# Stick-breaking attention weights from sigmoids and a multiplying scan along keys, in place of softplus, triangular matmuls and an exponential

## What was changed

The logits are now computed with queries as rows and keys along the free axis, one block of 128 queries at a time by its 1 to 4 blocks of keys, the widest block first in each head. ScalarE makes sigmoid(-z) and sigmoid(z) from the bank; VectorE runs a multiplying scan backwards along the keys; GpSimd multiplies the two; TensorE transposes the product block by block, ScalarE copies it from bank 4, and TensorE multiplies with V, one 128-query block at a time. The sigmoids and the window's Ln and Exp need different tables of ScalarE, which are loaded at named places. The places of the stick steps go from 21 steps on 0 to 1 to 23 steps on 0 to 0.92. The copy of the output to a separate tile is gone.

```diff
-STICK_STEPS = 1 + 2 * (2 * TC + 1) + 1 + 1
+STICK_STEPS = 1 + 2 * (2 * TC + 2) + 1 + 1
-STICK_ORDER = [(half, j) for half in range(2) for j in reversed(range(TC))]
+STICK_ORDER = [(half, i) for half in range(2) for i in reversed(range(TC))]
...
-    return ((stick, STICK_STEPS, 0, 1), (window, WINDOW_STEPS, 0, 0.95),
+    return ((stick, STICK_STEPS, 0, 0.92), (window, WINDOW_STEPS, 0, 0.95),
...
+def seen_keys(i):
+    return (i + 1) * P
+def z_view(k, n, i):
+    return k.bank[2 + n % 2][:, 0:seen_keys(i)]
... (TensorE)
-            pe.matmul(z_view(k, j), k.zk[:, half, j * P:j * P + P], k.aq[:, j * P:T], start=True, stop=False)
+            if n >= 2:
+                pe.wait_ge(*act_done.at("stick_keep", *at, n - 2))
+            z = z_view(k, n, i)
+            pe.matmul(z, ch(k.aq, i), k.zk[:, half, 0:seen_keys(i)], start=True, stop=False)
+            pe.matmul(ch(z, i), k.id_b[:], k.mask_b[:, 0:P], start=False, stop=True).then_inc(*mark("z", *at, n))
-        def log_weights(n, half, s):
-            mm = pe.matmul(z_view(k, s), k.negs[:, 0, :], keys_view(k.sp_t, s), ...)
-                mm = pe.matmul(z_view(k, s)[:, P:], k.negs[:, 1, :], keys_view(k.sp_t, s + 1), ...)
+        def turned(n, i):
+            pe.wait_ge(*k.pool_done.at("stick_w", *at, n))
+            pe.wait_ge(*(act_done.at("stick_wT", *at, n - 1) if n > 0 else act_done.at("vt", *at)))
+            for s in range(i + 1):
+                mm = pe.transpose(ch(bank[4], s), ch(k.stick_w[:, n % 2], s), k.ident)
-            for s in range(TC):
-                mm = pe.matmul(bank[5][r, s * P:T], k.vt[:, s, r], keys_view(k.w_t, s), ...)
+            pe.wait_ge(*act_done.at("stick_wT", *at, n))
+            for s in range(i + 1):
+                mm = pe.matmul(bank[5][r, i * P:i * P + P], k.vt[:, s, r], ch(k.stick_wT[:, n % 2], s), ...)
+        for n in range(2 * TC + 2):
+            if n < 2 * TC:
+                logits(n, *STICK_ORDER[n])
+            yield
+            if n >= 2:
+                output(n - 2, *STICK_ORDER[n - 2])
+            if 1 <= n <= 2 * TC:
+                turned(n - 1, STICK_ORDER[n - 1][1])
+            yield
... (ScalarE)
-                act.activation(e, z_view(k, j), ACT.Abs).then_inc(*mark())
-                act.activation(e, e, ACT.Exp, scale=-1.0).then_inc(*mark())
-                act.activation(e, e, ACT.Ln, bias=1.0).then_inc(*mark("e", *at, n))
-                act.activation(keys_view(k.w_t, s), z_view(k, s), ACT.Exp).then_inc(*mark("weights", *at, n - 1))
+                act.activation(k.keep[:, n % 2, 0:seen_keys(i)], z, ACT.Sigmoid, scale=-1.0).then_inc(*mark())
+                act.activation(k.stick_w[:, n % 2, 0:seen_keys(i)], z, ACT.Sigmoid).then_inc(*mark("stick_keep", *at, n))
+                act.activation(k.stick_wT[:, (n - 1) % 2, 0:seen_keys(i)], bank[4][:, 0:seen_keys(i)], ACT.Copy)
-        act.activation(k.ao[:], bank[5][:], ACT.Copy).then_inc(*mark("att_o", *at))
+        act.activation(k.y_hi[:, pair, :], bank[5][:], ACT.Copy).then_inc(*mark("att_y", layer, pair))
... (ScalarE, window)
+        ln_exp_tables()
         act.wait_ge(*pe_done.at("wq_sum", *at))
         inverse_root(k.rstd[:], bank[6][:], 1.0 / 64, "wq_root", *at)
+        sigmoid_tables()
...
+            ln_exp_tables()
             act.wait_ge(*dve_done.at("max", *at, half))
... (the exponentials of the half)
+            if half == 0:
+                sigmoid_tables()
... (VectorE)
-                dve.scalar_tensor_tensor(keys_view(k.sp_t, j), z_view(k, j), 0.0, k.e_t[...], ALU.max, ALU.add)
-                    dve.tensor_tensor(keys_view(k.sp_t, s, P), keys_view(k.sp_t, s, P), keys_view(k.sp_t, s + 1), ALU.add)
+                dve.wait_ge(*act_done.at("stick_keep", *at, n))
+                dve.tensor_tensor_scan(k.kept[:, n % 2, T - seen_keys(i):T][:, ::-1], keep[:, ::-1],
+                                       k.zeros[:, 0:1].to_broadcast([P, seen_keys(i)]), 1.0, ALU.mult,
+                                       ALU.add).then_inc(*mark("kept", *at, n))
... (GpSimd)
+                pool.wait_ge(*dve_done.at("kept", layer, pair, n))
+                pool.tensor_tensor(w, w, k.kept[:, n % 2, T - seen_keys(i) + 1:T + 1],
+                                   ALU.mult).then_inc(*mark("stick_w", layer, pair, n))
```

More of the change, by code:

```diff
@@ L58 @@
 VEC, NVEC = vector_layout()
-CONST_W = (("ident", P), ("ones", P), ("halves", P), ("tri_le", P), ("neg_tri", P), ("neg_ones", P),
+CONST_W = (("ident", P), ("ones", P), ("halves", P), ("tri_le", P),
            ("levels", LEVELS * P), ("sb_mask", P), ("swa_mask", 3 * P), ("cos128", T), ("sin128", T),
@@ L283, in attention_memory @@
     take = arena.take
-    k.negs = take("negs", [P, 2, P])
+    k.kept, k.zeros = take("kept", [P, 2, T + 8]), take("zeros", [P, 8])
     k.id_b, k.mask_b = take("id_b", [P, P], BF16), take("mask_b", [P, 4 * P], BF16)
@@ L293, in attention_memory @@
     k.lands = [take(n, [P, T]) for n in ("land_q", "land_k", "land_v", "land_w")]
-    k.aq, k.ao = [take(n, [P, T]) for n in ("q", "o")]
+    k.aq = take("q", [P, T])
     k.vt = take("vt", [P, TC, P])
-    k.e_t = take("e_t", [P, 2, T])
-    k.sp_t, k.w_t = take("sp_t", [P, KEYS]), take("w_t", [P, KEYS])
+    k.stick_w, k.keep = take("stick_w", [P, 2, T]), take("keep", [P, 2, T])
+    k.stick_wT = take("stick_wT", [P, 2, T])
     k.wq, k.wo = [take(n, [P, T]) for n in ("wq", "wo")]
@@ L303, in attention_memory @@
     k.st = take("st", [P, 5, TC])
-    k.zk, k.zwk = take("zk", [P, 2, T]), take("zwk", [P, 2, T])
     arena.at = shared
@@ L307, in attention_memory @@
     k.m_hi, k.m_lo = take("m_hi", [P, KT, T], F32R), take("m_lo", [P, KT, T], F32R)
+    k.zk, k.zwk = take("zk", [P, 2, T]), take("zwk", [P, 2, T])
     arena.at = shared
@@ L351, in interleave @@
         assert next(steps, None) is None
-STICK_STEPS = 1 + 2 * (2 * TC + 1) + 1 + 1
+STICK_STEPS = 1 + 2 * (2 * TC + 2) + 1 + 1
 WINDOW_STEPS = 6 + 2 * 9 + 1
-STICK_ORDER = [(half, j) for half in range(2) for j in reversed(range(TC))]
-Z_BANK_OF = {2: 0, 4: 2, 5: 1, 6: 4, 7: 3}
+STICK_ORDER = [(half, i) for half in range(2) for i in reversed(range(TC))]
 def filling(fill, parts):
@@ L734, in stick, with logits @@
         if pair > 0:
-            pe.wait_ge(*act_done.at("att_o", layer, pair - 1))
+            pe.wait_ge(*act_done.at("stick_wT", layer, pair - 1, 2 * TC - 1))
         for c in range(TC):
-            mm = pe.transpose(ch(bank[5], c), ch(k.lands[2], c), k.ident)
+            mm = pe.transpose(ch(bank[4], c), ch(k.lands[2], c), k.ident)
         mm.then_inc(*mark("v_t", *at))
         yield
-        def logits(n, half, j):
+        def logits(n, half, i):
             if n == 0:
                 pe.wait_ge(*dve_done.at("qk", *at))
-            if n in Z_BANK_OF:
-                pe.wait_ge(*act_done.at("weights", *at, Z_BANK_OF[n]))
-            pe.matmul(z_view(k, j), k.zk[:, half, j * P:j * P + P], k.aq[:, j * P:T], start=True, stop=False)
-            pe.matmul(z_view(k, j)[:, 0:P], k.id_b[:], k.mask_b[:, 0:P], start=False,
-                      stop=True).then_inc(*mark("z", *at, n))
@@ L762, in output @@
-        def output(half):
-            r = slice(half * 64, half * 64 + 64)
-            pe.wait_ge(*act_done.at("weights", *at, half * TC + TC - 1))
-            for s in range(TC):
[L766 to L770, removed]
+            if n >= 2:
+                pe.wait_ge(*act_done.at("stick_keep", *at, n - 2))
+            z = z_view(k, n, i)
@@ new lines, in logits @@
+            pe.matmul(z, ch(k.aq, i), k.zk[:, half, 0:seen_keys(i)], start=True, stop=False)
[5 more added lines that the diff above has]
+                mm = pe.transpose(ch(bank[4], s), ch(k.stick_w[:, n % 2], s), k.ident)
+            mm.then_inc(*mark("stick_wT", *at, n))
@@ new lines, in output @@
+        def output(n, half, i):
+            r = slice(half * 64, half * 64 + 64)
+            if n == 0 and pair > 0:
+                pe.wait_ge(*dve_done.at("att_y", layer, pair - 1))
+            pe.wait_ge(*act_done.at("stick_wT", *at, n))
+            for s in range(i + 1):
+                mm = pe.matmul(bank[5][r, i * P:i * P + P], k.vt[:, s, r], ch(k.stick_wT[:, n % 2], s), start=s == 0,
+                               stop=s == i)
+            mm.then_inc(*mark("att_o", *at, n))
+        for n in range(2 * TC + 2):
@@ L773, in stick @@
             yield
[L774 to L777, removed]
+            if n >= 2:
+                output(n - 2, *STICK_ORDER[n - 2])
+            if 1 <= n <= 2 * TC:
+                turned(n - 1, STICK_ORDER[n - 1][1])
             yield
-        output(1).then_inc(*mark("att_o", *at))
         yield
@@ L901, in ln_exp_tables, with sigmoid_tables @@
         act.preload_act_table_set("natural_log_exp_and_others")
+    def sigmoid_tables():
+        act.preload_act_table_set("sigmoid_and_others")
     def inverse_root(dst, src, scale, *event):
@@ L1233, in act_program @@
```

(67 more changed lines are left out.)

## The program it belongs to

```
z = jnp.einsum('bqhd,bshd->bhqs', qb, kb).astype(jnp.float32) * scale
strict = s_idx < t_idx
log_keep = jnp.where(strict, -jax.nn.softplus(z), 0.0)
tail = lax.cumsum(log_keep, axis=3, reverse=True) - log_keep
w = jnp.where(strict, jnp.exp(jax.nn.log_sigmoid(z) + tail), 0.0)
outs.append(jnp.einsum('bhqs,bshd->bqhd', w.astype(v.dtype), vb))
```

## Baseline

| what | value |
|---|---|
| time, median of 3 runs | 2773.27 us (2772.57 to 2779.37) |
| span of the profiled execution | 2770.7 us |
| TensorE busy | 2717.8 us (98%) |
| TensorE share of the chain that ended last | 86% |
| VectorE busy | 1515.3 us (55%) |
| ScalarE busy | 1160.4 us (42%) |
| GpSimd busy | 114.2 us (4%), idle in the attention layers |
| softplus steps L1264, L1266, L1268, one of 128x128 | 0.26, 0.31, 0.31 us |
| softplus steps L1264, L1266, L1268, one of 128x512 | 0.61, 0.63, 0.63 us |
| L1818 on VectorE, 128x128 and 128x512 | 0.29 and 0.69 us |
| copy of a 128x512 bank by ScalarE, L1312 | 0.59 us |
| exponentials of one window half, L1302 and L1304 | 4 x (0.47 + 0.20) + 0.30 us |
| rotation of the window's queries, L1840 to L1846 | 4 x 0.68 + 2 x 0.69 us |
| GpSimd product or sum of two 128x512 tiles (L2009, L2030) | 1.49 and 1.46 us |
| one head pair, by the trace (1299 to 1475 us holds three) | 58.5 us |

### Its profile

One profiled execution on the slowest core, in us unless ns is written; L12 is line 12 of the kernel. 1 busy time (PEld: TensorE's weight loads), 2 busy tenths in 40 slices (PEclk: granted clock), 3 DMA queues, 4 the chain that ended last, 5 costly groups with the idle time before them and its releaser, 6 DMA issues.

```text
span 2770.7 us, 30662 instructions
## 1 busy us (share of the span) xinstructions
PE 2717.8 (98%) x12366; PEld 2189.4 (79%) x12366; DVE 1515.3 (55%) x2093; ACT 1160.4 (42%) x1734; POOL 114.2 (4%) x79
## 2 busy tenths in 40 slices
PE   8999999999999999999999999999999999999998
PEld 6888878888887888887666888888876668888887
DVE  5666657465787747477444454444554445544443
ACT  6444344243475424254545333322444553333322
POOL 2333110000010000000000000000000000000000
PEclk9999999999999999999999999999999999999999
DMA  4111113223322322222111222222221112222222
GB/s 171 53 58 58 50 59 106 94 91 107 107 99 91 111 93 99 99 99 91 46 38 47 91 98 93 99 98 92 99 77 38 46 46 99 92 99 96 99 94 76
DMA packets 66955, 235.64 MB, mean 85 GB/s; under 512 B 7552, under 2 KB 8320, under 8 KB 66816
## 3 DMA queue, kind: packets, MB, share of 16 engines
q1 hardware_dynamic: 63504, 228.58, 23.7%
q10 hardware_dynamic: 3312, 5.12, 0.6%
HBM read 231.57 MB, written 2.10 MB: 84 GB/s over the span
## 4 chain that ended last, share of the span: by engine, by line
PE 86%; ACT 6%; DVE 5%; issue 2%; POOL 1%; DMA 0%; SPq 0%; ACTq 0%; DVEq 0%
PE bank L412 25%; PE bank L414 25%; PE bank L413 25%; PE bank L766 1%; PE bank L827 1%; ACT w_hi_k L897 1%; PE bank L755 1%; PE bank L806 1%; PE bank L746 1%; DVE w_lo_k L1393 1%; PE bank L758 1%; POOL q_mix L2003 1%; PE bank L819 1%; PE bank L562 0%; DVE xr_lru L1691 0%
## 5 line engine op out<-in xcount | busy, mean ns | idle before, releaser
L412 PE MATMUL bank<-x_hi_k,w_hi_k 128*128 128x512 f32 x2152 | 873.8, 406 | 11.8 <-DVE x_lo_k L1400 10.9
L897 ACT ACTIVATE w_hi_k<-raw_k 128x1024 fp32r<-128x1024 f32 x431 | 454.4, 1058 | 962.4 <-PE bank L414 960.3
L414 PE MATMUL bank<-x_hi_k,w_lo_k 128*128 128x512 f32 x2152 | 842.5, 391 | 0.0
L413 PE MATMUL bank<-x_lo_k,w_hi_k 128*128 128x512 f32 x2152 | 841.1, 391 | 0.0
L1393 DVE TENSOR_TENSOR w_lo_k<-raw_k,w_hi_k 128x1024 fp32r<-128x1024 f32 x431 | 532.8, 1236 | 174.4 <-ACT w_hi_k L897 174.4
L412 PEld LDWEIGHTS bank<-x_hi_k,w_hi_k 128*128 128x128 f32 x2152 | 406.0, 189 | 110.2 <-issue 14.1
L414 PEld LDWEIGHTS bank<-x_hi_k,w_lo_k 128*128 128x128 f32 x2152 | 405.2, 188 | 86.2
L413 PEld LDWEIGHTS bank<-x_lo_k,w_hi_k 128*128 128x128 f32 x2152 | 406.3, 189 | 84.2 <-issue 4.1
L412 PE MATMUL bank<-y_hi_k,w_hi_k 128*128 128x512 f32 x1136 | 445.5, 392 | 4.5 <-DVE y_lo_k L1726 3.2
L414 PE MATMUL bank<-y_hi_k,w_lo_k 128*128 128x512 f32 x1136 | 442.7, 390 | 0.0
L413 PE MATMUL bank<-y_lo_k,w_hi_k 128*128 128x512 f32 x1136 | 442.6, 390 | 0.0
(11 more groups left out here) (316 smaller groups left out, 2516.4 us busy)
## 6 DMA issues: line engine op xcount, KB each, us to landing
raw_k<-wstream SPq DMA_DIRECT2D x431, 512.0 KB, 3.2
outT<-h_k ACTq DMA_DIRECT2D x8, 256.0 KB, 2.9
h_k<-xT SPq DMA_DIRECT2D x4, 256.0 KB, 8.4
h_k<-xT ACTq DMA_DIRECT2D x4, 256.0 KB, 7.8
decay_mix<-constants ACTq DMA_DIRECT2D x4, 256.0 KB, 2.6
levels_mix<-constants SPq DMA_DIRECT2D x1, 448.0 KB, 11.3
vec_k<-vectors SPq DMA_DIRECT2D x1, 282.5 KB, 10.0
cos_mix<-constants SPq DMA_DIRECT2D x1, 256.0 KB, 10.3
```

The lines of the kernel that those rows point to most:

```text
L412: pe.matmul(dst, wh, rh, start=start, stop=False)
L413: pe.matmul(dst, wh, rl, start=False, stop=False)
L414: return pe.matmul(dst, wl, rh, start=False, stop=stop)
L897: act.activation(k.w_hi[:, u % SPLIT, :], k.raw[:, u % RAW, :], ACT.Copy).then_inc(*hi_done.mark())
```

## Measured

The edit hardly moved the run time (+0.46%).

The changed kernel takes 2786.55 us (median of 4 runs, 2785.21 to 2787.14); the kernel before took 2773.36 us beside it. The ratio is 1.0046, with a 95% interval of 1.0032 to 1.006: slower by 13 us. The profiled execution spans 2785.7 us, 15.0 more than before.

A forecast was written before the change was run, and what follows sets the result against it. TensorE was taken to set the time in the attention layers; 3.4 us saved against 3.9 us of new waits in each of 8 pairs made it 4 us slower, 2777 us, between 2754 and 2798.

The forecast's parts named there:

- the side: Whole kernel: 4 us slower, within 0.3%; chances 0.30 faster, 0.36 same, 0.34 slower.
- saved work: TensorE's queue in the attention layers: net 3.4 us less in each of 8 pairs, 27 us in all.
- new waits: TensorE's added waits in each pair: 2.5 us at the rotation and 1.4 us at the probabilities' transposes, together 3.9 us.
- The work taken from TensorE: Each pair: log-sum products of 6.5 us and V products of 4.6 us go; transposes and short passes add 7.7 us.
- The start of a pair: VectorE's first stick step, now 3.7 us with table load, sigmoids and scan, makes the window queries' rotation end 2.5 us later.
- Where the wait fell: At a pair's start: TensorE's added wait is for the rotated window queries, which end about 2.5 us later.
- The first window half: Behind its exponentials, a table load, copies, wide sigmoids and a scan give 1.4 us of new wait at the probabilities' transposes.
- strongest case for a clearly slower time: Five-engine chain from logits to transposes stalls TensorE at every wide block, some 3 us more a pair, about 2800 us.
- The case with the loads hidden: ScalarE's idle time hides most of the table loads, giving about 2757 us; no chance of its own.

## Looking back

### Why the prediction held within its range, and which of its steps missed

The forecast was 2777 us, 4 us slower, with 2754 to 2798 as the range; measured were 2786.55 us, 13 us slower. The range and the side hold, the size is a third of the measured one. The sum set 27 us of saved work against 31 us of new waits; the runs give about 20 us saved against 33 lost to table loads. Both terms were off to the same side.

**The main cause.** Table loads of ScalarE made the kernel slower. The sigmoids and the window's Ln and Exp need different tables, and the change adds five loads of 1.28 us to each of eight head pairs, two of them at the pair's start. With all five left out (and exponentials of the same shape and length in place of the sigmoids) the kernel took 2753.3 us, 33 us less than the changed kernel and 20 us less than the one before. So the rest of the change was a gain of about 20 us, and the loads turned it into a loss of 13. With the two loads at a pair's start kept and the three later ones left out it took 2774.2 us: 21 us for the two, 12 us for the three.

**The work taken from TensorE.** The forecast had 3.4 us less in its queue for each pair, 27 us in all, from log-sum and V products of 6.5 + 4.6 us against 60 short passes at 0.129 us. Measured is about 19 us: the kernel without loads spans 18.9 us less than the kernel before, with 3.4 us more of waits and 3.3 us less of halved clock. Both sides of the term were mis-sized. In one pair of the changed kernel, by the starts of weight loads, 56 of the 60 took 8.7 us without their waits for other engines, 0.156 each and not 0.129, so all 60 some 9.4 us and not 7.7. Most groups of them begin with a gap of 0.2 to 0.4 us (L762 are passes of the V product, L753 transposes, L411 the next projection):

```profile
1373.84 0.85 PEld L762 LDWEIGHTS bank<-stick_wT_att,vt_att 128*64 128x64 f32 x8 [0.33 <-issue]
...
1374.86 0.31 PEld L753 LDWEIGHTS bank<-con_k,stick_w_att 128*128 128x128 f32 x3 [0.17 <-issue]
1375.14 0.19 PEld L411 LDWEIGHTS bank<-x_hi_k,w_hi_k 128*128 128x128 f32 x1
```

Eleven passes occupy the queue for 1.63 us here (1373.84 to 1375.14, and 0.33 ahead of it), where 11 x 0.129 is 1.42. The products that went were worth more as well, by the same reading about 12 us a pair and not 11.1: in each half 1.42, 1.10, 0.77 and about 0.3 us for the log-sums, and some 2.4 us for the V product. That leaves 2.6 us a pair and not 3.4, about 21 us in eight, near the 19 measured.

**The start of a pair.** The forecast had the rotation of the window's queries end 2.5 us later, as VectorE's first stick step, wide and behind a table load, stands ahead of it. The place and the mechanism were right and the term too small: VectorE begins on the queries 7.3 us after the first logits, where it was 3.3, and ends 13.1 us after them, where it was 8.3, so 4.8 us later. The sum counted the load behind the root of the query norms and missed the one ahead of it, which stands in the same chain. It also missed that the first step of the rotation takes 1.46 us while GpSimd's product runs, and 0.69 otherwise. That 2.5 us a pair, 20 us in all, comes so near the 21 us which the two loads cost is in part luck: the delay itself is nearly twice as long. Without the load ahead of the root, which loads a table that is there already, the kernel took 2772.2 us, 14.3 us less, the same as the kernel before. The Trainium skill, page "ScalarE: Activation LUTs", section "What ACT_TABLE_LOAD costs", puts the load at 1283 ns, as measured here, and about 1380 ns of drain on top for a switch of sets. The trace shows no such drain: at the switch behind the root, the root's last step ends at 1361.54 us, the load starts at 1361.56 and the first sigmoid at 1362.85, 0.01 us after the load's end. The load ahead of the root lengthens the chain by 1.4 us in all (1.9 us from the start of the copy before it to the root, 0.5 without the load).

**Where the wait fell.** The forecast looked for it at the window's scores. It fell mostly one step earlier, at the transposes of the first stick weights: 27.1 us in eight pairs, with 3.8 us left for the rotated queries, against 18.0 us for them before. The two chains share the loads and the root, so a cut behind them moves the wait and does not remove it. With the narrowest block first, the wait at the transposes fell by 10 us and three others rose by 8 together in the fastest run, of 2777.5 us; the other three took 2784.8 to 2788.4 us at a lower granted clock, and the median stayed at 2785.2 us.

**The first window half.** The forecast had 1.4 us of wait at the transposes of the probabilities, as ScalarE loads a table and makes wide sigmoids behind the exponentials. TensorE waits 0.2 us there. It waits 1.1 us for the copy of turned stick weights, which stands right behind that load. So the cause and nearly the size were right and the consumer was wrong.

**What was not in the forecast.** The granted clock. Behind the waits of 3.9 us for the first stick weights TensorE runs at 1.2 GHz in place of 2.4 for some microseconds. That is so in six of the eight pairs; the first pair of each layer, where the wait is 1.7 us, keeps the full clock. Without the end of the run 18.8 us of full clock are missing, against 3.4 before. The Trainium skill, page "TensorE: Matmul & The Clock Gate", section "HAM oscillation — how this bites in real kernels", tells of a kernel that starts its matmuls cold after each wait for data; the trace agrees in kind (0.54 of full clock in the 5 us where the wait ends, full before it). But hardly any of it could be bought back by keeping TensorE busy: with TensorE fed extra matmuls through the wait the clock was full in both attention layers and the time only 3.3 us less, since TensorE then waited for the rotated queries, 10.2 us in place of 3.8.

**The rivals.** The forecast's strongest case for a clearly slower time, that the chain over five engines stalls TensorE at every wide block, didn't come: it waits for GpSimd eight times, once a pair. Moving GpSimd's product didn't help either. On VectorE the first one of a pair takes 0.69 us in place of 1.51, and yet the kernel took 2793.1 us, 6.6 us more: the rotation of the queries starts 0.7 us later and ends no sooner, TensorE waits for it 15.2 us in place of 3.8, and the granted clock falls behind that wait (0.66 of full clock from 1310 to 1315 us, where it was full), when no further wait hides it. The case with the loads hidden, put at 2757 us, is near the 2753.3 us that the kernel without loads took.

**What stays open.** The 12 us of the three later loads are measured together; 9.1 us of them are the wait before the V product, and how the rest divides between clock and shorter waits wasn't separated. The load between root and sigmoids, which real sigmoids need, wasn't taken out alone. Nor was the new placing of the stick steps (23 on 0 to 0.92) changed by itself; it is inside the gain of 20 us.

### What to carry to other kernels

When an engine changes its function in the middle of an interleaved stage, count every table load that stands in the chain to the first product, not the share of busy time: ScalarE was busy 42% of the run before and after, and a single superfluous load a pair was worth 14 us. Before shortening one link behind a shared chain, look which second consumer waits for the same links; here much of the wait moved there. An extra matmul stream that kept the clock up was worth only 3.3 us here, as another wait stopped the engine next.

### What the runs showed of the hardware that was not expected

A table load asked for by hand is carried out though its table is there already: the trace after has 24 loads more than before at the line of the Ln and Exp set, 3 in each of 8 pairs, each of 1283 ns, and eight of them, the first of each pair, change nothing; without them the kernel is 14.3 us faster. A backwards multiplying scan costs 1.225 us for 512 columns, as much as the forward one that the kernel has elsewhere (1.225), and 0.42 us for 128. VectorE's first rotation step took 1.46 us in place of 0.69 beside GpSimd's product of 512 columns, and that product 1.51 us, where the mean of all such products in a layer is 1.30. The run-to-run spread of the kernel with narrow blocks first goes with the granted clock: 2777.5 us at 0.997, and 2784.8 to 2788.4 at 0.992 to 0.994.
